# Hybrid decoder layer: channels on partitions throughout, norms as matrix products, w_down stationary, sample carried along

### Which function is being tuned?

```python
# D_MODEL 1024, SEQ 8192, BATCH 4, D_LRU 512, D_ATTN 512, 8 heads of 64, D_FF 2816
# sample: 32 sequences of 4 tokens, with states and a cache of 2048 keys and values
xn = rmsnorm(xp, norm_mix)
u, gate, q, k, v = project_in(xn, w_in)          # one projection, 2560 columns
# group A: width-4 causal conv on u, then the recurrence, along the sequence
r = sigmoid(block_diag(uc, w_a, b_a)); i = sigmoid(block_diag(uc, w_x, b_x))
log_a = -8 * r * softplus(-lam); a = exp(log_a)
bx = sqrt(-expm1(2 * log_a)) * (i * uc)
h = scan(h_t = a_t * h_{t-1} + bx_t);  y_lru = h * gelu(gate)
# group B: for (window, dilation) in ((128,1),(512,4),(2048,16)): softmax attention
# over the keys at distances 0, d, 2d, .. window; combined by their denominators
y_att = prompt_attention(q, k, v)
xp = xp + concat(rmsnorm(y_lru, g_lru), rmsnorm(y_att, g_attn)) @ w_out
xn2 = rmsnorm(xp, norm_ffn)
xp = xp + (silu(xn2 @ w_gate) * (xn2 @ w_up)) @ w_down
y_prompt = rmsnorm(xp, norm_final)
# the same layer for the sample, with its conv state, recurrent state and cache;
# also returned: states, the last 2048 keys and values, the sample's new k and v
```

### Which lines change?

Every activation stands with channels on partitions, in DRAM too: the host lays out x, weights, caches and outputs so. The RMSNorms' sums of squares are matmuls with a constant matrix of 1/1024 (or 1/512), which put the mean square of each token on all 128 partitions; ScalarE makes the factor from it by Ln and Exp. All transposes go. The norm's factor is multiplied in where a projection leaves PSUM, now mostly on VectorE. Square roots of the recurrence are Ln and Exp too. In the halo the conv and gate buffers alternate between two places, and the scan of tile n-1 stands in step n. Weights are cast by DMAs. In DB w_down is the stationary operand (22 matmuls of 512 tokens per chunk of 128 output channels), and the chunks are dealt evenly over the attention units, whose scores have two pairs of banks. The sample has no tile of its own: its projections stand in step 3, its cache in 16 pieces in steps 4 to 7, its output projection in the first attention, and its gate, up and down products beside those of tile 15.

```diff
-SMP = 16
+LAST = 15
-        xa = [view(mem_x, 0, [128, D]), view(mem_q, 8256, [128, D])]
-        xnT = sb("xnT", [128, 8, SUB], BF16)
-        thr = view(mem_t, 0, [128, 4, SUB])
-        wu = view(mem_w, 0, [128, 4, SUB])
+        def thr_of(n):
+            return view(mem_o, 0, [128, 4, SUB]) if n < 8 and n % 2 else view(mem_t, 0, [128, 4, SUB])
+        def wu_of(n):
+            return view(mem_o, 8192, [128, 4, SUB]) if n < 8 and n % 2 else view(mem_w, 0, [128, 4, SUB])
+        def pe_xs(pe, n, i):
...
+            for k in range(2):
+                m = pe.matmul(bank(b), lhsT=ones_d[:], rhs=xsq(n, i)[:, k, :], start=(i == 0 and k == 0), stop=(i == 3 and k == 1))
         def pe_scores(pe, n, g):
-            b0 = P(n - 1)
+            b0 = 2 + 2 * (g % 2)
...
+                pe.wait_ge(*act_att.at(n, "exp", g - 2))
-                m = pe.matmul(bank(Q(n) + blk)[0:bs, :], lhsT=hmid[:, f, blk * bs:(blk + 1) * bs], rhs=wd[:, (f % 2) * 512:(f % 2 + 1) * 512],
-                              start=(f == 0), stop=(f == NFF - 1))
+        def pe_down(pe, n, d, f0, f1):
+            for f in range(f0, f1):
...
+                if f == 0 and d > 0 and (n < LAST or d >= 2):
+                    pe.wait_ge(*dve_ffn.at(n, "add", d - (2 if n == LAST else 1)))
+                m = pe.matmul(bank(dbank(n, d)), lhsT=ring[:, slot_of(n, k), j, :], rhs=hmid[:, f, :], start=(f == 0), stop=(f == NFF - 1))
+                if n == LAST:
+                    m = pe.matmul(bank(3)[:, 384 + d * 16:400 + d * 16], lhsT=ring[:, slot_of(n, k), j, :], rhs=hmid_s[:, f, :], start=(f == 0), stop=(f == NFF - 1))
+        def pe_AC(pe, n):
+            m = n + 1
...
+            pe_group(pe, m, "u", 0)
+            pe_norm_l(pe, n)
+            pe_group(pe, m, "u", 1)
+            if n > 8:
+                pe_x2s(pe, n - 1, 7)
+            pe_group(pe, m, "u", 2)
+            pe_norm_a(pe, n)
+            pe_group(pe, m, "u", 3)
+            pe_rv(pe, m)
+            for j in range(4):
+                pe_group(pe, m, "q", j)
+            for j in range(4):
+                pe_out(pe, n, 2 * j)
+                if j > 0:
+                    pe_x1s(pe, n, 2 * j - 2)
+                pe_group(pe, m, "k", j)
+                pe_out(pe, n, 2 * j + 1)
...
         def pe_DB(pe, n):
+            pe_scores(pe, m, 0)
+            pe_scores(pe, m, 1)
+            if old:
+                pe_down(pe, n, 0, 0, NFF)
             for g in range(NU):
+                if g + 2 < NU:
+                    pe_scores(pe, m, g + 2)
+                if old:
+                    f0 = (0, 6, 11, 17, 22)
+                    pe_down(pe, n, 1 + g // 4, f0[g % 4], f0[g % 4 + 1])
...
+                pe_values(pe, m, g)
+        def dve_u(dve, n, c):
...
+            dve.tensor_tensor(out=u_main[:, c, 3:3 + SUB], in0=bank(pbank(n, "u", c)), in1=rs_of(n), op=ALU.mult).then_inc(*dve_proj.on(n, "u", c))
+        def pe_step(pe, n):
+            after = groups(n)[4:]
+            for j in range(4):
+                pe_group(pe, n, "u", j)
+            if n >= 4:
+                pe_rv(pe, n)
+            if n == 3:
+                pe_smp_proj(pe)
+            for c in range(4):
+                pe_gate(pe, n, c)
+                if n < 8:
+                    pe_xs(pe, n + 1, c)
+                for kind, j in after[2 * c:2 * c + 2]:
+                    pe_group(pe, n, kind, j)
...
```

More of the change, by code:

```diff
@@ L73, in _consts @@
         mx[:, kb, :] = v4.astype(np.float32) + v16.astype(np.float32)
-    c["mxa"] = mx[:, 1:5, :].reshape(128, 512).astype(ml_dtypes.bfloat16)
-    c["mxf"] = mx[:, 0, :].astype(ml_dtypes.bfloat16)
-    ms = np.zeros((128, 9, 4), np.float32)
+    out[:, 256:768] = mx[:, 1:5, :].reshape(128, 512)
+    out[:, 768:896] = mx[:, 0, :]
+    ms = np.zeros((128, 8, 4), np.float32)
     for i in range(4):
-        qpos = 2048 + i
         for b in range(4):
[L80 to L94, removed]
@@ L95, in _consts @@
-    c["msmp"] = ms.reshape(128, 36).astype(ml_dtypes.bfloat16)
-    return c
-def groups(n):
[L101 to L111, removed]
+            dist = 2048 + i - (1536 + 128 * b + np.arange(128))
@@ new lines, in _masks @@
+            ms[:, b, i] = ((dist >= 0) & (dist <= 128)).astype(np.float32) + ((dist >= 0) & (dist <= 512) & (dist % 4 == 0))
+        ms[:, 4 + i, i] = 1.0
+    out[:, 896:928] = ms.reshape(128, 32)
+    for k in range(16):
+        for i in range(16):
+            if k // 4 == i // 4 and i >= k:
+                out[k, 928 + i] = 3.0 if i == k else 1.0
+    return out.astype(ml_dtypes.bfloat16)
+def groups(n):
+    u, q, k, v, g = ([(kind, j) for j in range(4)] for kind in "uqkvg")
+    if n < 4:
+        return u
+    if n < 8:
+        return u + k + v
+    if n == 8:
+        return u + k + v + q + g
+    return u + q + k + v + g
@@ new lines, in sp_y @@
+        def sp_y(sp, n, d):
+            sp.wait_ge(*dve_ffn.at(n, "y", d))
+            sp.dma_start(out=o_y[n - 8, d], in_=y_st[d % 4]).then_inc(*y_out[d % 4].on(n, d))
+        def sp_AC(sp, n):
+            if n == LAST:
+                for d in range(4):
+                    sp_res(sp, n, d)
+                for d in range(4):
+                    sp_y(sp, n - 1, 2 * d)
+                    sp_y(sp, n - 1, 2 * d + 1)
+                    if d < 2:
+                        sp_res(sp, n, 4 + 2 * d)
+                        sp_res(sp, n, 5 + 2 * d)
+                return
+            for k in range(20):
+                sp_tile(sp, n, k)
+                if k == 7:
+                    for d in range(4):
+                        sp_res(sp, n, d)
+                if k >= 16:
+                    d = k - 16
+                    if n > 8:
+                        sp_y(sp, n - 1, 2 * d)
+                        sp_y(sp, n - 1, 2 * d + 1)
+                    if d < 2:
+                        sp_res(sp, n, 4 + 2 * d)
+                        sp_res(sp, n, 5 + 2 * d)
@@ L561, in sync_program @@
+            sp_x(sp, 9, 0)
+            sp_x(sp, 9, 1)
+            sp_vload(sp, 8)
+            sp_x(sp, 9, 2)
+            sp_x(sp, 9, 3)
+            for n in range(8, LAST + 1):
                 sp_AC(sp, n)
@@ new lines, in pe_norm_a, with pe_out @@
+        def pe_norm_a(pe, n):
+            pe.wait_ge(*dve_att.at(n, "y", 3, 1))
+            pe.wait_ge(*pool_mix.at(n, "ya", 2))
+            pe.wait_ge(*act_mix.at(n, "ya3"))
+            for c in range(4):
+                m = pe.matmul(bank(6), lhsT=ones_h[:], rhs=ysq[:, 4 + c, :], start=(c == 0), stop=(c == 3))
+            m.then_inc(*pe_mix.on(n, "ya"))
+        def pe_out(pe, n, d):
+            b = 4 + d % 2
+            if d == 0:
+                pe.wait_ge(*dve_mix.at(n, "ysa", 3))
+                if n == 8:
+                    pe.wait_ge(*wo_in.at("all"))
+                if n == LAST:
+                    pe.wait_ge(*act_att.at(n, "exp", NU - 1))
+            if d < 2:
+                if n < LAST:
+                    pe.wait_ge(*evacuated(n + 1, "q", 2 + d))
+            else:
+                pe.wait_ge(*dve_mix.at(n, "x1", d - 2))
+            for kc in range(8):
+                y = ylru[:, kc, :] if kc < 4 else yatt[:, kc - 4, :]
+                m = pe.matmul(bank(b), lhsT=w_out_bf[:, kc, d * 128:(d + 1) * 128], rhs=y, start=(kc == 0), stop=(kc == 7))
+            m.then_inc(*pe_mix.on(n, "out", d))
@@ new lines, in pe_DB @@
+        def pe_DB(pe, n):
+            if n == LAST:
+                for d in range(8):
+                    pe_down(pe, n, d, 0, NFF)
+                    if d > 0:
+                        pe_x2s(pe, n, d - 1)
+                pe_x2s(pe, n, 7)
+                pe.wait_ge(*dve_smp.at("x2q"))
+                for kc in range(8):
+                    m = pe.matmul(bank(5)[:, 0:16], lhsT=ones_d[:], rhs=f_x2q[:, kc, :], start=(kc == 0), stop=(kc == 7))
+                m.then_inc(*pe_smp.on("x2s"))
@@ L902, in pe_smp_values @@
[L902 to L915 removed]
+            old = n >= 8
@@ new lines, in pe_smp_gates, with pe_smp_new @@
+        def pe_smp_gates(pe):
+            pe.wait_ge(*pool_smp.at("ucb"))
+            pe.wait_ge(*dve_smp.at("g"))
+            for z in range(2):
+                for c in range(4):
+                    m = pe.matmul(bank(5)[:, 256 + 64 * z + 16 * c:272 + 64 * z + 16 * c], lhsT=Wax[:, 4 * z + c, :], rhs=s_ucb[:, c, :], start=True, stop=True)
+            m.then_inc(*pe_smp.on("gates"))
+        def pe_smp_new(pe):
+            pe.wait_ge(*dve_smp.at("qz", 1))
+            pe.wait_ge(*dve_smp.at("kT"))
+            pe.wait_ge(*dve_smp.at("vf"))
+            for c in range(4):
+                m = pe.matmul(bank(7)[0:16, 384 + 32 * c:416 + 32 * c], lhsT=kT_s[:, c, :], rhs=qz_s[:, c, :, :].rearrange("p e t -> p (e t)"), start=True, stop=True)
+            m.then_inc(*pe_smp.on("qk new"))
@@ new lines, in pe_smp_new_values @@
+        def pe_smp_new_values(pe):
+            pe.wait_ge(*dve_smp.at("E new"))
+            pe.wait_ge(*dve_smp.at("vN"))
+            pe.wait_ge(*dve_smp.at("vf"))
```

(148 more changed lines are left out.)

2402 lines of the change are left out of this document (1138 added, 1264 removed).

### What did one profiled run look like?

One profiled execution on the slowest core, in us unless ns is written; L12 is line 12 of the kernel. 1 busy time (PEld: TensorE's weight loads), 2 busy tenths in 40 slices (PEclk: granted clock), 3 DMA queues, 4 the chain that ended last, 5 costly groups with the idle time before them and its releaser, 6 DMA issues.

```text
span 2820.1 us, 39189 instructions; the slowest of 8 cores (2788.7 to 2820.1 us)
## 1 busy us (share of the span) xinstructions
PE 2009.2 (71%) x12531; PEld 989.0 (35%) x12734; DVE 1204.6 (43%) x1839; ACT 969.9 (34%) x1455; POOL 476.3 (17%) x731
## 2 busy tenths in 40 slices
PE   1222444465897898799798878978897888679764
PEld 0111121223443444444343343434343433334432
DVE  1555555444444444353454444445324533342121
ACT  1344334435334433424332441344133323412110
POOL 2446443101100100010011011011101110030310
PEclk9555666675898999999899999989986999889775
DMA  5557657211372354265146325624441453274636
GB/s 113 146 160 211 176 167 193 69 50 45 81 197 77 110 180 127 65 198 161 39 130 199 112 79 150 194 61 130 151 142 43 134 165 110 68 212 143 187 101 216
DMA packets 173295, 373.18 MB, mean 132 GB/s; under 512 B 29382, under 2 KB 35398, under 8 KB 173098
## 3 DMA queue, kind: packets, MB, share of 16 engines
q1 hardware_dynamic: 142666, 282.96, 34.5%
q0 software_dynamic: 30432, 87.71, 11.3%
HBM read 324.79 MB, written 57.32 MB: 135 GB/s over the span
## 4 chain that ended last, share of the span: by engine, by line
PE 52%; DVE 14%; issue 11%; ACT 11%; DMA 7%; POOL 2%; SPq 1%; DVEq 0%; ACTq 0%; POOLq 0%; another core or an unknown queue 0%
PE psum L805 20%; PE psum L647 10%; PE psum L829 7%; PE psum L755 4%; ACT mem_g L1154 3%; DVE mem_w L1270 3%; PE psum L718 2%; PE psum L639 2%; DVE mem_w L1300 2%; DMA mem_r<-wu_s 2%; ACT mem_t L1026 2%; PE psum L693 2%; DMA o_vwin<-mem_x 2%; DVE mem_w L1298 1%; DVE mem_q L1444 1%
## 5 line engine op out<-in xcount | busy, mean ns | idle before, releaser
L805 PE MATMUL psum<-mem_g,mem_r 128*128 128x512 bf16 (+1 forms) x3104 | 643.3, 361 | 36.9 <-DMA mem_r<-wg_s 12.4
L805 PEld LDWEIGHTS psum<-mem_g,mem_r 128*128 128x128 bf16 x3168 | 289.7, 100 | 374.3 <-issue 83.6
L829 PE MATMUL psum<-mem_r,mem_g 128*128 128x512 bf16 (+1 forms) x1371 | 391.9, 426 | 34.2 <-DVE mem_g L1339 12.1
L1154 ACT ACTIVATE mem_g<-psum 128x1024 bf16<-128x1024 f32 x224 | 229.3, 1024 | 405.2 <-PE psum L693 378.3
L1426 DVE TENSOR_TENSOR mem_g<-mem_q,psum 128x512 bf16<-128x512 f32 (+1 forms) x198 | 124.2, 629 | 444.0 <-PE psum L805 442.7
L1117 ACT ACTIVATE mem_q<-psum 128x512 f32<-128x512 f32 (+1 forms) x198 | 109.2, 551 | 493.8 <-PE psum L805 463.6
L647 PE MATMUL psum<-xnT,mem_r 128*128 128x512 bf16 (+1 forms) x995 | 204.6, 354 | 13.5 <-DVE mem_q L1226 11.1
L829 PEld LDWEIGHTS psum<-mem_r,mem_g 128*128 128x128 bf16 (+1 forms) x1452 | 146.5, 108 | 187.7 <-issue 99.2
L668 PE MATMUL psum<-mem_u,Wa_bd 128*128 128x512 bf16 x57 | 27.1, 475 | 253.3 <-DVE mem_w L1282 226.9
L1454 DVE TENSOR_TENSOR mem_g<-mem_g,mxa 128x1024 bf16<-128x1024 bf16 x128 | 94.4, 741 | 236.8 <-ACT mem_g L1154 236.7
L714 PE MATMUL psum<-mem_g,mem_kv 128*128 128x128 bf16 x512 | 58.3, 284 | 129.5 <-DVE mem_q L1444 89.9
(11 more groups left out here) (188 smaller groups left out, 2690.5 us busy)
## 6 DMA issues: line engine op xcount, KB each, us to landing
mem_r<-wg_s SPq DMA_DIRECT2D x198, 256.0 KB, 4.0
mem_r<-wu_s SPq DMA_DIRECT2D x198, 256.0 KB, 3.7
mem_r<-wd_s SPq DMA_DIRECT2D x198, 256.0 KB, 2.7
mem_r<-wi_s SPq DMA_DIRECT2D x160, 256.0 KB, 3.6
mem_x<-xs SPq DMA_DIRECT2D x46, 512.0 KB, 4.4
mem_g<-xs SPq DMA_DIRECT2D x32, 512.0 KB, 7.1
o_y<-mem_g SPq DMA_DIRECT2D x32, 512.0 KB, 3.7
mem_q<-xs SPq DMA_DIRECT2D x18, 512.0 KB, 4.7
```

The costliest lines, as they stand in the source:

```text
L805: m = pe.matmul(bank(b0 + (w == "u"))[:, 0:NT], lhsT=ring[:, slot_of(n, k), kc, :], rhs=xn2T[:, kc, 0:NT], start=(kc == 0), stop=(kc == 7))
L829: m = pe.matmul(bank(Q(n) + blk)[0:bs, :], lhsT=hmid[:, f, blk * bs:(blk + 1) * bs], rhs=wd[:, (f % 2) * 512:(f % 2 + 1) * 512], start=(f ...
L1154: act.activation(out=E[g % 3], in_=bank(P(n), 2), func=AF.Exp, scale=0.125).then_inc(*act_att.on(m, "exp", g))
```

### How fast was the old version?

| what | value |
|---|---|
| timed, median of 3 | 2799.01 us |
| span of the profiled execution (slowest core; all: 2788.7 to 2820.1) | 2820.1 us |
| PE busy | 2009.2 us (71%), 12531 matmuls |
| DVE busy | 1204.6 us (43%) |
| ACT busy | 969.9 us (34%) |
| POOL busy | 476.3 us (17%) |
| chain that ended last | PE 52%, DVE 14%, issue 11%, ACT 11%, DMA 7% |
| DMA | 373.18 MB, mean 132 GB/s |

### What happened to the run time?

New time over old: 0.8024, so faster.

The changed kernel takes 2244.55 us (median of 4 runs, 2242.39 to 2245.15) where the kernel before takes 2798.78 us beside it: ratio 0.8024, 95% interval 0.8013 to 0.8035, 554 us less. Some executions of a kernel on this chip are slowed by a lower clock on one die; all comparisons here leave them out.

The account below looks back on a forecast made before the run. Latency was taken to bound the kernel before the main stages, TensorE within them; 2820 less 215, 195 and 160 is 2250 us, and 20 us less for timed runs gives 2230 us, range 2100 to 2400.

Parts of the forecast that it names:

- 215 us up to the first main stage: Start, nine warm-up steps and first attention: about 500 us where it was 715, a saving of 215 us.
- 195 in the main stages: Seven main stages, limited by TensorE: 28 us saved in each, about 195 us in all.
- 160 in the end: Last stage and sample after the main stages: 200 us where it was 362, a saving of 160 us.
- The 20 us that it took off: Whole kernel: timed runs lie 20 us below the profile's span, so 2250 us becomes 2230.
- The warm-up was latency-bound: Warm-up steps of 70 us: convolution, gates and scan hand over through single buffers; new steps 35, 52 and 60 us.
- a stage fall from 250 to 222 us: Main stages: second score banks and dealt w_down products fill most of TensorE's idle time; 222 us with stalls and lowered clock.
- the sample's 528 products of 16 columns: Last stage: a second, 16-column matmul for the sample beside each of 528, costing some 45 us.
- The strongest way to a slower kernel: Eviction multiplications and norm products limit VectorE and ScalarE; warm-up steps 70 us, stages 290, total about 2880; slower: 0.03.

### Why was the prediction right, and where it was not?

**In sum.** It said 2230 us (2100 to 2400) and it came to 2244.55. Its three savings were 215 us up to the first main stage, 195 in the main stages and 160 in the end; the traces show 231, 156 and 163. That 16 us too little and 39 too much partly cancel is luck. The 20 us that it took off, for the span of the profile over the timed runs, are the lowered clock of the core it read: six of the eight cores took 2789 to 2794 us in that profile. The main cause of the 554 us is waiting that went away in three places. The warm-up's norm chain held VectorE up (left out of the kernel before by itself it gives 160 us, 2799 to 2640). The sample's own tile kept TensorE mostly idle (left out by itself it gives about 174 us, 2799 to 2625). DB, the part with the down products and the next tile's attention, fell from 103 to 81 us a stage, 149 us in all; the late start of its attention, put back in the changed kernel, costs 59 us (2303), and 9 us of each stage's 21 stay unexplained.

**The warm-up was latency-bound: right; the reason given for it was wrong.** The prediction said that conv, gates and scan handed over through single buffers. What held the step at 60 to 70 us was VectorE's own queue. Each block of tokens was squared by ScalarE, its factor made by GpSimd in two instructions, then multiplied in by VectorE, and VectorE stood at that multiplication for 173 us of the 580. With the factor left out and the single buffers kept, the steps fell to 42 to 49 us, about as long as most of the changed kernel's (32 to 53). The last step alone, 75 us, did not move. Norms by matrix products do without that multiplication: the factor is needed only where a projection leaves PSUM, and VectorE's longest total wait in the changed warm-up is 24 us. The Trainium skill, in "TensorE: Matmul & The Clock Gate", section "Architectural detail: the array is 16× 32×32, not 1× 128×128", says that ScalarE and VectorE work strictly first in, first out; the trace agrees, the conv products behind that multiplication being delayed by it: ScalarE waited 201.5 us for them, and 105.3 with the factor left out. Taking the second buffers and the later scan together from the changed kernel costs 77 us, most of it in the later steps: they are needed there, but they did not hold the steps of the kernel before. The 160 and the 77 us come from different kernels and are not to be added. The rest of the 217 us was not taken apart.

**The stages: both sizes off in opposite ways, the mechanism half wrong.** The prediction had a stage fall from 250 to 222 us. Six of the seven came to 218.3 us, better than said. But the seven before have a mean of 245 us on core 3, as the first three take only 233 to 237; 250 is the mean of the last six on core 0, one of them slowed to 274 by its clock. And the first new stage took 249. The prediction laid the gain on the second pair of score banks and on the dealing of w_down's products. With one pair of banks the main stages take 218.2 us, no more; the 12 us that it costs in all lie mostly in the first attention. What shows an effect is when the first exponential comes: 10 us after the first down product before, 0.3 us after it now. Before, ScalarE did the recurrence's twelve activations and two extra table loads ahead of it. With the recurrence put ahead again, in its new form of 16 activations, it came 13 us late and a stage took 8.6 us more. One pair of banks on top of that costs under 1, the products ahead of the scores some 3 more; those products alone, with two pairs and the late recurrence, cost nothing (2240.7 us). Of DB's 21 us, 9 stay unexplained; the stationary w_down, the order of VectorE's work and the table loads were not tried. Outside DB the stages gained little: from the fourth stage on the window's keys were projected a second time, and AC took 65 us, 56 in the changed kernel; but in the second and third stage AC takes 54 us, where it took 49 to 50.

**The first stage has a wait that was not foreseen.** 249 us, not 218: in the first AC (the output projection between the next tile's input projections) a residual input lands 40 us late and TensorE stands for 28.5 us, because the 11 casts of w_down's weights, issued just then, keep the DMA engines at a share of 0.96 from 517 to 558 us. With the casts issued later the kernel took 2253.52 us, and the wait stood at the first gate weights, 49 us of the chain. In neither of the two places are they hidden. This is a term that the prediction left out, 31 us of the 39 by which the stages fell short.

**The end: right, one term mis-sized.** 200 us were forecast, 184 measured. The prediction gave the sample's 528 products of 16 columns beside tile 15's some 45 us, 85 ns each. In 80 us of the gate and up products TensorE did 333 pairs, 240 ns a pair, where a product of 512 columns alone takes 216 (64 of them in 13.81 us): 24 ns each, 13 us in all.

```profile
L819 PE MATMUL psum<-mem_g,mem_r 128*128 128x512 bf16 x333 | 80.4, 376 | 0.0
L821 PE MATMUL psum<-mem_s,mem_r 128*128 128x16 bf16 x333 | 56.7, 170 | 0.0
...
1019.02 13.81 PE psum L819 x64
```

The kernel before without any sample has nearly the same time from tile 15's attention to the end, 182 us. So nearly the whole tile was overhead of serial small work and of weights loaded once more: 94 us at a TensorE busy for 42, and the stretch with the sample's attention between the down products took 128 us where it takes 61 without. On the 24 ns the Trainium skill, "TensorE: Matmul & The Clock Gate", section "Wait — 56ns, not 53.3ns?", says that the spacing of products never falls below about 25 ns however narrow they are; the trace agrees.

**The strongest way to a slower kernel did not come.** VectorE and ScalarE got the multiplications at every eviction and the norms' logarithms, yet in AC VectorE is busy for 35 of 56 us and ScalarE for 17, and in a warm-up step they are busy for 28 and 25 of 51. The prediction's slow case was also added up wrong: steps left at 70 us and stages at 290, with the end's saving kept, give about 2920 us and not 2880.

### What carries over to other kernels?

Look for the instruction at which an in-order engine stands for a factor made by a chain of small steps on other engines, and move the factor behind the big product. That wait was worth 160 us in the kernel before, and the list of waits shows it by name; second buffers with a later scan were worth 77 us in the changed one. Give a batch of a few rows no pass of its own: put its narrow products beside the wide ones that use the same weights. Before buying buffers or banks for a stage, ask what the first instruction of its slowest engine waits for.

### What did the runs show of the hardware?

- At a granted clock of 1.00, a product of 16 columns behind one of 512 with the same contents of the stationary operand cost 24 ns, its weight load included (333 pairs in 80 us, 240 ns a pair against 216).
- While 11 DMAs that cast 512 KB pieces from DRAM to DRAM were under way, an ordinary load of 256 KB of weights needed a median of 50.2 us to land, where the median over the changed kernel is 2.7 us. The Trainium skill, "DMA: Bandwidth & Descriptors", section "SWDGE vs HWDGE vs iDMA", says that both kinds of queue, GpSimd's for the casts and SP's for the loads, are served in turn by the same DMA engines. That they share them agrees; that turns were short does not show here.

```profile
wf_s<-w_ffn POOLq DMA_DIRECT2D x11, 512.0 KB, 31.2
mem_r<-wi_s SPq DMA_DIRECT2D x12, 256.0 KB, 2.8
mem_g<-xs SPq DMA_DIRECT2D x8, 256.0 KB, 3.3
mem_r<-wf_s SPq DMA_DIRECT2D x8, 256.0 KB, 50.2
```

These are the DMA issues (copies, size each, median us to landing) of the run with the late casts, from 480 to 560 us: the loads issued ahead of the casts land in about 3 us, those behind them in 50.
- The second pair of score banks, which lets the scores run one exponential of 1.02 us further ahead, gave nothing measurable in a stage where TensorE had the down products to fill in (218.2 us with one pair, 218.3 with two).
